# The sample group's work unit split into five interleaved parts instead of three, in a fused decoder layer

## What was changed

The unit's three parts become five. Before, the parts were: the pages of unit i+1 (both samples); the weights of unit i; the scores of unit i+1 and then the values of unit i. After: pages of the first sample; weights; pages of the second sample; values; scores (with the turning of a finished pair's result behind them). The projection of a supertile offers 30 places instead of 19, some inside a latent pair and inside a conv pair; the attention offers the places it had. VectorE's convolution taps of the prompt, six in one run before, are issued one or two at a time at several places. The query transposes move a little against the `b` products. The page number at which GpSimd begins its weight loads is worked out with 5 parts instead of 3.

```diff
     def second_half(nt):
         if nt == TS:
-            return (("uq", 0), ("uq", 1), ("cv", 3), ("qb", 0), ("uq", 2), ("qb", 1), ("uq", 3), ("b", 0), ("b", 1), ("qb", 2), ("qb", 3), ("b", 2), ("b", 3))
+            return (("uq", 0), ("uq", 1), ("cv", 3), ("qb", 0), ("uq", 2), ("qb", 1), ("uq", 3), ("b", 0), ("qb", 2), ("b", 1), ("qb", 3), ("b", 2), ("b", 3))
...
-        return (2, 3, 5, 7, 8, 9, 11, 12) if nt == TS else ()
+        return (1, 2, 3, 5, 7, 8, 10, 12) if nt == TS else ()
...
-    N_THIRD = PRE + 3 * NUNIT
-    H_PROJ = PRE + 3 * (NUNIT * 60 // 136)
-    Y_PROJ = 19 * NS
+    N_PART = PRE + 5 * NUNIT
+    H_PROJ = PRE + 5 * (NUNIT * 60 // 136)
+    Y_PROJ = 30 * NS
...
# TensorE
-        def sample_pages(i):
+        def sample_pages(i, a):
...
-            for a in range(2):
-                h.wait_ge(xb_ld[(2 * n + a) % NXB], 16 * ((2 * n + a) // NXB + 1))
-            for a in range(2):
-                X = Xb[(2 * n + a) % NXB]
-                for kc in range(2):
...
+            h.wait_ge(xb_ld[(2 * n + a) % NXB], 16 * ((2 * n + a) // NXB + 1))
+            X = Xb[(2 * n + a) % NXB]
+            for kc in range(2):
...
+            if a == 0:
+                return
             open1("xr", i)
...
-            i = k // 3
-            if k % 3 == 1:
+            i, more = k // 5, k // 5 + 1 < NUNIT
+            if k % 5 == 1:
                 sample_weights(i)
-            elif k % 3 == 0:
-                if i + 1 < NUNIT:
-                    sample_pages(i + 1)
-            else:
-                if i + 1 < NUNIT:
+            elif k % 5 == 3:
+                sample_values(i)
+            elif k % 5 == 4:
+                if more:
                     sample_scores(i + 1)
-                sample_values(i)
+                sample_turned(i)
+            elif more:
+                sample_pages(i + 1, k % 5 // 2)
...
# TensorE, a pair of conv products: a place between its halves
             for c in range(2):
+                if c:
+                    yield
...
# VectorE: one tap
+            def tap(j, k):
+                u, cv = U[:, j, k:k + n], cvt[j % 2][:, 0:n]
+                after(1)
+                if k:
+                    up(h.scalar_tensor_tensor(out=cv, in0=u, scalar=convw[:, j, k:k + 1], in1=cv, op0=ALU.mult, op1=ALU.add))
+                else:
+                    up(h.tensor_scalar(out=cv, in0=u, scalar1=convw[:, j, 0:1], scalar2=None, op0=ALU.mult))
```

More of the change, by code:

```diff
@@ L384, in build, with weave @@
     PRE = 3
-    N_THIRD = PRE + 3 * NUNIT
-    H_PROJ = PRE + 3 * (NUNIT * 60 // 136)
-    Y_PROJ = 19 * NS
+    N_PART = PRE + 5 * NUNIT
+    H_PROJ = PRE + 5 * (NUNIT * 60 // 136)
+    Y_PROJ = 30 * NS
     Y_PRE = 16
     Y_ATT = Y_PRE + len(blks)
-    def weave(steps, third, h0, h1, n_yield):
+    def weave(steps, part, h0, h1, n_yield):
         y, k = 0, h0
@@ L395, in weave @@
             while k < h0 + (h1 - h0) * y // n_yield:
-                third(k)
+                part(k)
                 k += 1
@@ L476, in filled, with count_again @@
             m.then_inc(ps_full, 1)
+        def count_again(*k):
+            n_full[0] += 1
+            filled_at[k] = n_full[0]
         def mm(o, lhs, rhs, KC):
@@ L499, in conv @@
                 o = open2("cv", p, j)
+                n_full[0] -= 1
                 if p == 0 and j == 0:
@@ L502, in conv @@
                 for c in range(2):
+                    if c:
+                        yield
                     c0 = CONV0 + CD * (c + 1) + j * 128
                     m = mm(o[:, c * 512:c * 512 + n], lambda kc: w_in1[:, kc, c0:c0 + 128], lambda kc: hTp[:, kc, 0:n], 8)
+                count_again("cv", p, j)
                 filled(m)
             for t in range(nt):
-                latents(t)
+                yield from latents(t)
                 yield
             for j in range(3):
-                conv(j)
+                yield from conv(j)
                 yield
             for t in range(nt):
+                if p and t == 2:
+                    yield
                 h.wait_ge(nb_rdy, tile0(p) + t + 1)
@@ L530, in proj @@
                     filled(m)
-                yield
+                    yield
                 for t in range(nt):
+                    if t == 2:
+                        yield
                     o = open1("V", p, t)
@@ L555, in proj @@
                 elif what == "cv":
-                    conv(t)
+                    yield from conv(t)
                 elif what == "b":
@@ L683, in sample_pages @@
             n = page_unit(i)
-            for a in range(2):
-                h.wait_ge(xb_ld[(2 * n + a) % NXB], 16 * ((2 * n + a) // NXB + 1))
-            for a in range(2):
-                X = Xb[(2 * n + a) % NXB]
-                for kc in range(2):
[L689 to L693, removed]
+            h.wait_ge(xb_ld[(2 * n + a) % NXB], 16 * ((2 * n + a) // NXB + 1))
+            X = Xb[(2 * n + a) % NXB]
+            for kc in range(2):
+                open1("xt", i, a, kc)
+                o = bank_bf("xt", i, a, kc)
+                for j in range(TOK):
+                    m = h.transpose(o[:, j * 128:(j + 1) * 128], X[:, j * KVL + kc * 128:j * KVL + (kc + 1) * 128], ident[:])
+                filled(m)
+            if a == 0:
+                return
             open1("xr", i)
@@ L752, in sample_values, with sample_turned @@
             filled(m)
+        def sample_turned(i):
+            pr, k = unit(i)
             if k == NU:
@@ L864, in prelude, with part @@
                 sample_scores(0)
-        def third(k):
+        def part(k):
             if k < PRE:
@@ L869, in third @@
             k -= PRE
-            i = k // 3
-            if k % 3 == 1:
+            i, more = k // 5, k // 5 + 1 < NUNIT
+            if k % 5 == 1:
                 sample_weights(i)
-            elif k % 3 == 0:
-                if i + 1 < NUNIT:
-                    sample_pages(i + 1)
-            else:
-                if i + 1 < NUNIT:
+            elif k % 5 == 3:
+                sample_values(i)
+            elif k % 5 == 4:
+                if more:
                     sample_scores(i + 1)
-                sample_values(i)
-        weave((y for p in range(1, NS + 1) for y in proj(p)), third, 0, H_PROJ, Y_PROJ)
+                sample_turned(i)
+            elif more:
+                sample_pages(i + 1, k % 5 // 2)
+        weave((y for p in range(1, NS + 1) for y in proj(p)), part, 0, H_PROJ, Y_PROJ)
         h.wait_ge(*last_out[7])
         small.remove(7)
-        weave(attention(), third, H_PROJ, N_THIRD, Y_ATT)
+        weave(attention(), part, H_PROJ, N_PART, Y_ATT)
         small.append(7)
@@ L964, in gate @@
                 up(h.copy(out=cg[j % 2][:, 0:n], in_=dbl("cv", p, j)[:, 0:n]), cg_rdy)
+            yield
             gate(0)
-            yield
-            gate(1)
             yield
@@ L973, in proj @@
             for t in range(nt):
+                if t == 2:
+                    yield
+                    gate(1)
+                    yield
                 if p > 1:
@@ L985, in proj @@
             up(h.copy(out=krb[:, 0:nt, :], in_=krt[:, 0:nt, :]), krb_rdy)
+            if nt < TS:
+                gate(1)
+            yield
             gate(2)
@@ L1082, in sample_pages @@
             h.wait_ge(*full("s", i - 1))
[L1083 to L1086, removed]
+            h.wait_ge(*full("xt", i, a, 1))
+            after()
+            out(h.copy(out=XT[a][:, 1, :, :].rearrange("p t k -> p (t k)"), in_=bank_bf("xt", i, a, 1)), "xt", i, a, 1)
         h.wait_ge(c_ld, 16)
@@ L1108, in third @@
             k -= PRE
-            i = k // 3
+            i = k // 5
             if i + 1 < NUNIT:
-                if k % 3 == 0:
-                    sample_pages(i + 1)
-                elif k % 3 == 2:
+                if k % 5 in (0, 2):
+                    sample_pages(i + 1, k % 5 // 2)
+                elif k % 5 == 4:
                     sample_weights(i + 1)
-        weave((y for p in range(1, NS + 1) for y in proj(p)), third, 0, H_PROJ, Y_PROJ)
-        weave(attention(), third, H_PROJ, N_THIRD, Y_ATT)
+        weave((y for p in range(1, NS + 1) for y in proj(p)), part, 0, H_PROJ, Y_PROJ)
+        weave(attention(), part, H_PROJ, N_PART, Y_ATT)
         def deviation(n):
@@ L1267, in proj @@
             for j in range(3):
+                if p and j == 2:
+                    tap(0, 0)
+                yield
                 conv_in(j)
@@ L1274, in proj @@
             if p:
+                yield
+                tap(0, 1)
                 yield
@@ L1283, in proj @@
                 yield
+                tap(0, 2)
+                yield
                 h.wait_ge(*full("krT", p))
@@ L1286, in proj @@
                 out(copy(krS[:, 0, :], bank_bf("krT", p)[0:QKR, 0:SW]), "krT", p)
+                tap(1, 0)
                 yield
@@ L1306, in taps @@
                 js = (j0, j0 + 1)
[L1307 to L1312, removed]
```

(50 more changed lines are left out.)

## What the kernel has to compute

```python
def mixer_in(h, ...):
    z = h @ w_in
    q_lat, kv_lat, kr, conv_in, gates = jnp.split(z, SPLITS, axis=-1)
    q = (rms_norm(q_lat, q_norm_g) @ w_uq).reshape(B, T, N_HEADS, QK_HEAD)
    ...
    b_g, c_g, v_c = jnp.split(conv_in, 3, axis=-1)
    u = c_g * v_c
...
def short_conv(full, conv_w, T):            # three taps over u, then times b_g
...
def sample_attention(...):
    def scores(c, kr):
        return (einsum('bhtl,bkl->bhtk', q_abs, c) + einsum('bhtr,bkr->bhtk', q_r, kr)) * ATTN_SCALE
    def step(carry, pid):
        m, l, acc = carry
        c, kr = cache_kv_latent[layer, pid], cache_k_rope[layer, pid]
        s = scores(c, kr)
        m_new = maximum(m, max(s, -1)); corr = exp(m - m_new); p = exp(s - m_new[..., None])
        acc = acc * corr[..., None] + einsum('bhtk,bkl->bhtl', p, c)
        return (m_new, l * corr + sum(p, -1), acc), None
    o_lat = acc / l[..., None]
```

## The kernel as it stood

| | |
|---|---|
| median of 3 runs | 3523.48 us (3522.68 to 3532.01) |
| the profiled execution | 3521.04 us, span 3519.5 us |
| TensorE matmul busy | 2956.6 us, 84% |
| VectorE busy | 1967.2 us, 56% |
| ScalarE busy | 1362.7 us, 39% |
| GpSimd busy | 510.9 us, 15% |
| gathers (software queue) | 195.45 MB, 34.9% of the 16 DMA engines' span |
| chain that ended last | PE 59%, DMA 12% (8% the gathers), DVE 11%, issue 10%, ACT 6% |

### Its profile

One profiled execution on the slowest core, in us unless ns is written; L12 is line 12 of the kernel. 1 busy time (PEld: TensorE's weight loads), 2 busy tenths in 40 slices (PEclk: granted clock), 3 DMA queues, 4 the chain that ended last, 5 costly groups with the idle time before them and its releaser, 6 DMA issues.

```text
span 3519.5 us, 74180 instructions; the slowest of 8 cores (3492.7 to 3519.5 us)
## 1 busy us (share of the span) xinstructions
PE 2956.6 (84%) x24824; PEld 1725.1 (49%) x24824; DVE 1967.2 (56%) x3482; ACT 1362.7 (39%) x2042; POOL 510.9 (15%) x460
## 2 busy tenths in 40 slices
PE   1777787878758678889888888987999999999997
PEld 1555555555445455554555555533444444444444
DVE  0655565556557566666666666533456455455444
ACT  1444444444325344543455444422233233233221
POOL 2011111111112121110111011112211311211300
PEclk8999889989979899999999999998999999999998
DMA  9578757688796785876645343546443343353353
GB/s 175 109 142 148 143 117 154 130 142 147 130 202 115 117 143 83 133 122 127 120 86 107 70 100 64 100 136 160 115 166 104 131 168 114 108 168 114 111 171 122
DMA packets 166088, 450.16 MB, mean 128 GB/s; under 512 B 25667, under 2 KB 78147, under 8 KB 148427
## 3 DMA queue, kind: packets, MB, share of 16 engines
q0 software_dynamic: 75264, 195.45, 34.9%
q1 hardware_dynamic: 90463, 249.97, 23.7%
HBM read 577.82 MB, written 74.51 MB: 185 GB/s over the span
## 4 chain that ended last, share of the span: by engine, by line
PE 59%; DMA 12%; DVE 11%; issue 10%; ACT 6%; DVEq 1%; POOL 1%; SPq 0%; ACTq 0%; POOLq 0%
PE ps_pair L480 28%; PE ps_pair L835 9%; DMA sb_Xb<-pool,sb_ptT 8%; PE ps_pair L692 6%; PE ps_pair L726 3%; PE ps_pair L580 2%; PE ps_pair L604 2%; PE ps_one L751 2%; DVE sb_smx L1465 1%; PE ps_one L620 1%; PE ps_one L740 1%; ACT sb_PTb L1046 1%; DVE sb_TG L1450 1%; PE ps_pair L730 1%; DVE sb_aT L1206 1%
## 5 line engine op out<-in xcount | busy, mean ns | idle before, releaser
L480 PE MATMUL ps_pair<-sb_h2Tb,sb_w_fs 128*128 128x512 bf16 (+1 forms) x3040 | 630.8, 369 | 27.2 <-DMA sb_w_fs<-w_d 15.0
L1746 POOL DMA_INDIRECT sb_Xb<-pool,sb_ptT x256 | 244.2, 954 | 1833.4 <-PE ps_one L751 527.5
L480 PEld LDWEIGHTS ps_pair<-sb_h2Tb,sb_w_fs 128*128 128x128 bf16 x3040 | 289.3, 99 | 365.9 <-issue 43.6
L692 PE MATMUL ps_pair<-sb_ident,sb_Xb 128*128 128x128 bf16 x4096 | 292.9, 236 | 155.8 <-DMA sb_Xb<-pool,sb_ptT 109.6
L1366 DVE TENSOR_REDUCE sb_mx<-ps_pair 128x1 f32<-128x512 f32 (+2 forms) x576 | 331.0, 616 | 84.0 <-PE ps_pair L580 41.9
L1074 ACT ACTIVATE sb_Ps<-ps_pair,sb_sm_n 128x1024 bf16<-128x1024 f32 (+1 forms) x136 | 145.6, 1070 | 549.0 <-DVE sb_sm_n L1467 361.7
L692 PEld LDWEIGHTS ps_pair<-sb_ident,sb_Xb 128*128 128x128 bf16 x4096 | 270.2, 107 | 175.8 <-issue 170.9
L1086 ACT COPY sb_XT<-ps_pair 128x1024 bf16<-128x1024 bf16 x256 | 250.9, 1014 | 220.7 <-PE ps_pair L692 204.6
L1046 ACT ACTIVATE sb_PTb<-ps_pair 128x1024 bf16<-128x1024 f32 x320 | 286.1, 899 | 129.2 <-PE ps_pair L604 76.1
L1206 DVE TENSOR_TENSOR sb_aT<-sb_SIL,ps_pair 128x512 bf16<-128x512 f32 (+1 forms) x198 | 126.8, 643 | 356.0 <-ACT sb_SIL L1173 352.7
L835 PE MATMUL ps_pair<-sb_w_f,sb_aT 128*128 128x512 bf16 x1452 | 318.4, 379 | 3.6 <-DVE sb_aT L1206 3.6
(11 more groups left out here) (215 smaller groups left out, 4222.5 us busy)
## 6 DMA issues: line engine op xcount, KB each, us to landing
sb_w_fs<-w_d SPq DMA_DIRECT2D x95, 1024.0 KB, 6.3
sb_xr<-xpT SPq DMA_DIRECT2D x64, 256.0 KB, 9.2
sb_R<-xp SPq DMA_DIRECT2D x32, 512.0 KB, 4.3
yp<-sb_R SPq DMA_DIRECT2D x32, 512.0 KB, 5.4
w_d<-w_ff POOLq DMA_DIRECT2D x22, 512.0 KB, 14.0
hT_d<-sb_hT SPq DMA_DIRECT2D x8, 1024.0 KB, 13.0
sb_wq<-w_ada POOLq DMA_DIRECT2D x32, 256.0 KB, 19.2
sb_hT<-hT_d SPq DMA_DIRECT2D x8, 1024.0 KB, 7.2
```

The costliest lines, as they stand in the source:

```text
L480: m = h.matmul(o, lhs(kc), rhs(kc), start=kc == 0, stop=kc == KC - 1)
L692: m = h.transpose(o[:, j * 128:(j + 1) * 128], X[:, j * KVL + kc * 128:j * KVL + (kc + 1) * 128], ident[:])
L1746: h.indirect_dma_start(out=Xb[m % NXB][:, :], out_offset=None, in_=pool_d[g][:, :], in_offset=bass.IndirectOffsetOnAxis(ap=ptT[0:NPG, 2 * ...
```

## Forecast, written ahead of the run

TensorE was taken to set the pace, though often idle, with room on VectorE and ScalarE. The terms -75 - 25 - 15 + 40 = -75 us gave about 3450 us, with a range of 3385 to 3520 us.

## On the chip

Change in run time: +3.3%.

The changed kernel takes 3641.11 us (median of 4 runs, 3633.45 to 3925.19) against 3523.08 us before (median of 4): a ratio of 1.0328, 95% interval 1.0301 to 1.0354. It is slower by 118 us, where 73 us less was forecast. Each kernel had some executions that ran longer, with one die at a lower granted clock: a median given with an interval has them in, the ratios and the medians given without an interval leave them out. The profiled execution took 3647.31 us, with a span of 3645.5 us on its slowest core.

A forecast was written before the change was run, and what follows sets the result against it.

The forecast's parts named there:

- The gathers are waited for less, 75 us of 109.6: TensorE between 150 and 2300 us: earlier, separate requests for the two page gathers take 75 of 109.6 us of waits off.
- The values ahead of the scores only release the page buffers sooner: Sample units: values first, so gathers are asked for 21 and 27 us after the release; no cost counted in the sum.
- 25 us off the waits for the exponential (`sb_Ps`) and for VectorE's copies (`sb_XR`, `sb_PTs`): Ahead of page and head transposes: smaller copies and split conv taps take 25 us off waits of 39.2, 19.0 and 18.2.
- 40 us given back by later landings of the gathers: DMA engines, busy 0.77 of the time: the same bytes in a shorter stretch land later, costing 40 us.
- A higher clock, worth 15 us: Projections: fewer gaps lift TensorE's granted clock from 0.90 to 0.92 over 687 busy us, up to 15 us gained.
- The slower way, 3625 us: TensorE waits for the exponential, 0.75 us in each of 136 units, nothing won from gathers: about 3625 us; chance of slower 0.12.

## Looking back

### Why the prediction was wrong

The kernel took 3641 us against 3523 before, where 3450 was forecast. The main cause of the loss: the change puts the values of a sample unit ahead of the scores of the next one, and so takes away the work with which TensorE covered the softmax. After the scores, maximum and exponential hold two of the six PSUM banks of the ring for 3 us; with the 1.06 us of the values behind the scores the ring came round to those banks 1.37 us too early in 54 places, without them 2.43 us too early in 64. These waits grew from 74 to 156 us in the attention, which took 1425 us instead of 1302. With the order of scores and values alone turned round in a kernel otherwise equal (three parts a unit), the waits went from 64 to 146 us and the attention from 1303 to 1401 us.

Step by step:

- *The gathers are waited for less, 75 us of 109.6.* Right as a wait: 34.4 us are left, and up to 920 us no core waited more than 7 us for gathers, where each had waited 39 to 51. But it did not become time. The projections on the slowest core took 985.5 us against 976.8: in place of the gathers TensorE waited there for the exponential ahead of the transposes of the weights (75.5 us in 34 waits, 0.5 us before), and for VectorE's products in conv (22.6 us, 8.6 before). On other cores some of it arrived: their projections ended at 925 to 966 us, where all ended at 965 to 977 before, and the slowest core sets the time.
- *The values ahead of the scores only release the page buffers sooner.* This is the step that failed. The prediction priced what the swap gives and not what it takes away: the work behind the scores stood at nothing in its sum. Measured, it was 82 us more waits for the scores' banks, and matmuls 63 us slower, in the attention. Five slots with the values put back behind the scores, in the attention alone, gave a ratio of 0.9975 (0.9944 to 1.0006), against 1.0328 for the change.
- *25 us off the waits for the exponential (`sb_Ps`) and for VectorE's copies (`sb_XR`, `sb_PTs`), as copies and conv taps come in smaller lumps.* The wrong sign for the first, which rose from 39.2 to 89.4 us ahead of the page transposes alone. The two others did fall, from 19.0 us to none ahead of the head transposes and from 18.2 to 5.3 us ahead of the values, but 28.5 us of waits for `sb_XR` came up ahead of the values.
- *40 us given back by later landings of the gathers.* Not seen: in the projections no wait for gathers is left on the slowest core, and the DMA engines' share there was 0.70 instead of 0.75.
- *A higher clock, worth 15 us.* In the projections the mean rose from 0.91 to 0.92, yet TensorE was busy 727.5 us there instead of 707.9. In the attention it fell from 0.95 to 0.91, and there the same matmuls took 1145 us instead of 1082. With 79 us of useless matmuls behind the scores the clock was 0.95 again and the attention 50 us shorter. So of the 123 us about half are idle time (280 against 220 us) and half slower matmuls. The Trainium skill, "TensorE: Matmul & The Clock Gate", section "A second HAM failure mode: psum-queue depth-cycling", tells of a kernel whose short idles between groups, as it cycles PSUM banks, make the clock swing between its levels. These traces agree: with the attention read in slices of 5 us, the granted clock was below full in 54 of 260 before, down to 0.50, in 107 of 285 after, and in 50 of 275 with the useless matmuls.
- *The slower way, 3625 us.* It came within 16 us of the 3641 measured by luck, since the reason was another than it gave. It blamed the distance of 2/5 of a cycle between the scores and the weights that need their exponential. In the attention this was not it: with that distance kept and only the values put back behind the scores, the waits were 59.0 us, no more than before; with more distance and the values a slot later the kernel was at 1.0209 of before (1.0131 to 1.0288). In the projections the wait that it named did appear, the 75.5 us above. Its chain of 3 us was the right one: cutting about 1 us from it by a shorter maximum brought the kernel back to 0.9999 (0.9971 to 1.0028). Given that the chain could be read in the trace, a chance of 0.12 was too low.

The rule in the Trainium skill, "Perfetto Trace Analysis", section "Optimizing Tensor Performance", that groups of matmuls should rotate through different PSUM banks so that eviction overlaps the next group, is kept by the kernel in both orders. Here the ring is six banks and the eviction of one pair 3 us, so the rotation comes round too soon by 1.37 or by 2.43 us.

What stays open: whether the waits for the exponential in the projections (75.5 us) come from the order or from the nearness of the parts; every experiment left that stretch as changed.

### What to carry to other kernels

Before moving a piece of work off the place behind a producer, look at what waits for that producer's buffers and how long its release chain is; as a first estimate, a piece that needs no buffer of the same ring is worth its own length there, once for each time the ring comes round too soon. Here that is 1.06 us in 64 places, 68 us, and the attention lost 99 to 123 us, since the clock fell too. The work directly behind the scores was cover, not clutter: keep independent matmuls behind the product whose result needs a long eviction, and split or spread the others. When a wait names a tile that the waiting instruction does not read, look in the kernel for what that tile's producer frees, here a pair of PSUM banks; sum these waits, divide by their number, and compare with the work that could stand in them.

### What the runs showed that was not expected

- Adding 1200 matmuls (79.0 us busy) to the attention shortened it by 50 us: TensorE's idle time fell from 280 to 220 us and the granted clock rose from 0.91 to 0.95, so that the other matmuls took 68 us less. It was expected to cost nothing, not to gain.
- The changed projections spread the cores apart. Before, all eight ended them within 965 to 977 us; with the changed projections and the attention put back to three parts, four cores ended at 920 to 930 us (granted clock 0.94 up to 910 us on one of them, core 5) and the four of the other die at 956 to 994 us (0.91 on core 1). Which die was ahead went with the chip, not with the kernel: cores 4 to 7 led in all four kernels traced on one chip, cores 0 to 3 in both traced on another, while in the kernel before the two dies' whole times lay within 20 us on both. By these figures some 40 us of gain (an estimate) are hidden from a metric that takes the slowest core. The cause was not tried.
